# Splitting the mixer-time weight loads of a hybrid RWKV-7 / GLA / mixture-of-experts block into pieces of 32 partitions

## The chip, the cores and the metric

The kernel runs on one core of one Trainium2 chip. The metric is the device time of one execution in microseconds, the median of several runs. Times inside an execution are counted from the start of its span. Transfer sizes are given as the profile gives them: a load of "2048.0 KB" is 2.097 million bytes.

## The reference, cut to what matters

One layer works on 256 tokens of width 1024, all in fp32: RMSNorm, one input projection, two groups of heads (RWKV-7 time mixing and gated linear attention), one output projection `w_out` of 1024 x 1024, a residual, then a top-4-of-32 mixture of experts, a per-layer input embedding with a gate, and a final RMSNorm.

```python
h = h + jnp.concatenate([y_rw, y_gla], axis=-1) @ w_out[i]
u = rmsnorm(h, norm_ffn[i])
h = h + moe(u, w_router[i], b_router[i], w1[i], b1[i], w2[i], b2[i])
...
hgl = xb @ w1[e] + b1[e]                       # w1[e]: 1024 x 2048
act = (x_lin + 1.0) * (x_glu * jax.nn.sigmoid(SWIGLU_ALPHA * x_glu))
return (act @ w2[e] + b2[e]) * w_b[:, None]    # w2[e]: 1024 x 1024
```

Each expert has 8192 KB of `w1` and 4096 KB of `w2`. The kernel reads all 32 experts, 393,216 KB in all, and every byte of them comes from HBM once.

## The kernel before, in words

**Stages.** The engines first compute the input projection and the mixer (up to about 200 us), then the output projection, the router and the gathering of tokens (to 214 us), then a loop over 32 experts, two to a turn (even and odd), then a tail with the embedding gate and the final norm. An expert takes up to 64 tokens. On TensorE it is a `w1_stage` (64 matmuls against four chunks of `w1`) and a `w2_stage` (two chunks of `w2`, between which the previous expert is scattered and the next one gathered).

**Buffers.** `w1` goes into four buffers for even experts (`W1B[0]`, pieces of the `ring` tensor) and four for odd ones (`W1B[1]`, which are the tensors `lg`, `ka`, `bu` and `bkv` that the mixer uses before). `w2` goes into two buffers, `W2B`, also in `ring`. A chunk is 128 partitions x 16 KB, 2048 KB. `w_out` takes two transfers of that size, with runs of 4 KB.

**The queue of loads.** Nearly all loads are issued by SP, in one order written out by hand (lines 305 to 428). SP waits on a semaphore that says a buffer is free, issues a load, and goes on to the next wait, so that a wait that takes long holds up all that is written behind it. During the mixer this order is: `gla_norm` (line 353), the two halves of `w_out` (`load_wout`, line 349), the norm rows `rw_gn_w` and `rw_gn_b` (line 359), the first chunk of even `w1` (`load_w1(0, 0, 0)`), the first chunk of `w2` (`load_w2(0, 0)`), `x` again for the residual (line 365), `w1` chunks (odd, 0), (even, 1) and (odd, 3), the second `w2` chunk, the expert biases `b1` (line 375, 32 partitions x 8 KB), and `w1` chunks (even, 3), (odd, 1), (even, 2) and (odd, 2). ACT issues `p` and `w_ple` (lines 758 and 759) when the expert loop begins. From then on `stream` issues each further chunk as soon as TensorE has signalled that its buffer is used (`w1_used`, `w2_used`).

**Waits on the landings.** Every load adds 16 to its semaphore when it has landed. TensorE waits for `wout_in` and `wout2_in` before the output projection (lines 1722 and 1761), for `b1_in` ahead of `turn_b1` (line 1800; the transposes are on line 1797), and for `landed_e`, `landed_o` and `landed_2` in the two expert stages. DVE waits for `x_in` ahead of the residual (line 1069, the addition is on line 1071), POOL for `rows_in` (line 540, its next instruction is on line 542).

Of the kernel before, what the change touches and what calls it, by code (L numbers as in the profile page):

```python
# [25 lines left out]
P = 128  # L26
# [49 lines left out]
def hybrid_block(nc, x, p, norm_mix, w_in, shift_mu, rw_w0, rw_w2, rw_a0, rw_a2, rw_g2, rw_kk, rw_ka, rw_rk,  # L76
# [8 lines left out]
    with ExitStack() as ctx:  # L85
# [9 lines left out]
        def slot(i, n=1):  # L95
            return RING[:, i * SLOT_F:(i + n) * SLOT_F]
# [65 lines left out]
            return a.rearrange("p (h t) -> p h t", h=HP)  # L162

        HALF = (slice(0, 64), slice(64, 128))


        MT = slot(2, 2).rearrange("p (m w) -> p m w", m=16)
# [38 lines left out]
        W1B = ([slot(2 * c, 2) for c in range(W1C)], [LG[:, 0:4096], KA[:, :], BU[:, :], BKV[:, :]])  # L206
        W2B = [slot(8 + 2 * c, 2) for c in range(W2C)]
# [18 lines left out]
        def col(name, i, n=1):  # L226
# [3 lines left out]
        x_in, x1_in, vec_in, small_in, wout_in, wout2_in, rows_in, brow_in, out_done = (  # L230
            sem(s) for s in ("x_in", "x1_in", "vec_in", "small_in", "wout_in", "wout2_in", "rows_in", "brow_in", "out_done"))
        nm_in, lora_in = sem("nm_in"), sem("lora_in")
        win = [sem(f"win{i}") for i in range(7)]
        landed_e = [sem(f"landed_e{i}") for i in range(W1C)]
        landed_o = [sem(f"landed_o{i}") for i in range(W1C)]
        landed_2 = [sem(f"landed_2{i}") for i in range(W2C)]
# [62 lines left out]
        w1_v = w1.rearrange("a e (c q j) n -> a e c q (j n)", q=P, j=2)  # L299
        w2_v = w2.rearrange("a e (c q j) n -> a e c q (j n)", q=P, j=4)  # L300
# [5 lines left out]
        def _(sp):  # L306
# [3 lines left out]
            def load_cols(i, s, n, c0, w):  # L310
                dst = RING[:, s * SLOT_F:s * SLOT_F + KC * w].rearrange("p (k n) -> p k n", k=KC)
                sp.dma_start(dst, w_in[0, :, c0:c0 + w].rearrange("(k q) n -> q k n", q=P)).then_inc(win[i], 16)

            def load_w1(e, odd, c):
                sp.dma_start(W1B[odd][c], w1_v[0, e, c]).then_inc((landed_o if odd else landed_e)[c], 16)

            def load_w2(e, c):
                sp.dma_start(W2B[c], w2_v[0, e, c]).then_inc(landed_2[c], 16)  # L318

            load_cols(0, 0, 1, 3 * RW, 256)  # L320
            for name, k in VROWS[1:]:
                sp.dma_start(VEC[VAT[name]:VAT[name] + k, :], vec_src[name]).then_inc(vec_in, 16)
# [23 lines left out]

            def load_wout(first, s, signal):

                sp.dma_start(slot(s, 2).rearrange("p (k n) -> p k n", k=4),
                             w_out[0, first:first + 512, :].rearrange("(k q) n -> q k n", q=P)).then_inc(signal, 16)  # L350

            sp.wait_ge(tile_ps, 18)
            sp.dma_start(GLN, gla_norm[0].partition_broadcast(P)).then_inc(rows_in, 16)
# [4 lines left out]
            for r, src in enumerate((rw_gn_w, rw_gn_b)):  # L358
                sp.dma_start(GNWB[:, r, :], src[0].partition_broadcast(P)).then_inc(rows_in, 16)
            sp.wait_ge(gg_ps, 2)  # L360
            load_w1(0, 0, 0)
            sp.wait_ge(go_ps, 2)
            load_w2(0, 0)
            sp.wait_ge(wu_ps, 2)
            sp.dma_start(XB3, x.rearrange("a (t q) d -> q (a t) d", q=P)).then_inc(x_in, 16)
            sp.wait_ge(y_gla, 1)
            load_w1(1, 1, 0)
            sp.wait_ge(reff_ps, 1)
            load_w1(0, 0, 1)
            sp.wait_ge(bv_ok, 1)  # L370
            load_w1(1, 1, 3)
            sp.wait_ge(o_ps, 3)
            load_w2(0, 1)
            sp.wait_ge(ovar, 3)
            sp.dma_start(B1R[0:NE, :], b1[0]).then_inc(b1_in, 16)
            sp.wait_ge(wg_used, 1)
            load_w1(0, 0, 3)
            sp.wait_ge(yt_ps, 4)
            load_w1(1, 1, 1)
            sp.wait_ge(wout_used, 1)  # L380
            load_w1(0, 0, 2)
            sp.wait_ge(lg_ps, 3)
            load_w1(1, 1, 2)

            def stream(nb):

# [852 lines left out]
        def _(pe):  # L1239
# [110 lines left out]
            for grp in TOK_ORDER:  # L1350
# [12 lines left out]
                if grp == 7:  # L1363
                    for first in range(2):
                        for h in range(HP):
                            for c in range(2):
                                for q in range(2):
                                    j, tt = (q, q) if first == 0 else (1 - q, q)
                                    rj = HALF[j]
                                    ins = mm(bank(6 + tt)[rj, P * h + 64 * c:P * h + 64 * (c + 1)],  # L1370
# [23 lines left out]
            def mats(n, u):  # L1394
# [5 lines left out]
                if n >= 2:  # L1400
                    pe.wait_ge(mat_ok, n - 1)
                quarters = [(c, j, HALF[j], slice(P * t + 64 * c, P * t + 64 * (c + 1)), slice(64 * c, 64 * (c + 1)))
                            for c in range(2) for j in range(2)]
# [315 lines left out]
            pe.wait_ge(h_ok, 3)  # L1719
            read_out()  # L1720
            pe.wait_ge(yt_a, 2)
            pe.wait_ge(wout_in, 16)
            w_out_gla(0, (4,))
            pe.wait_ge(reff_ok, 2)
            pe.wait_ge(o_ps, 2)
# [32 lines left out]

            ms = RT8[3]
            pe.wait_ge(yt_a, 3)  # L1760
            pe.wait_ge(wout2_in, 16)
            w_out_rest(0, 0, range(4))
            turn_rwkv(1)
            w_out_rest(0, 1, range(4)).then_inc(wout_ps, 1)
# [89 lines left out]
            def w1_stage(i, h, odd, start=START, ple=None):  # L1854

                pe.wait_ge(xg_ok, i + 1)
                pe.wait_ge(t_ok, i * 2 + 1)

                on = landed_o if odd else landed_e
                pe.wait_ge(on[start], h * 16 + 16)  # L1860
                for k in range(KC):
                    if k % 2 == 0:
                        pe.wait_ge(on[k // 2], h * 16 + 16)
                    w = W1B[odd][k // 2][:, 2048 * (k % 2):2048 * (k % 2 + 1)]
                    for half in range(2):
                        if ple is not None and k == 0 and half == 1:
                            pe.wait_ge(pt_ok, 2 * ple + 2)
                        mm(bank(4 + half)[0:64, :], XG[:, k, :], w[:, 512 * half:512 * (half + 1)], k == 0, k == KC - 1, True)
                        ins = mm(bank(4 + half)[64:128, :], XG[:, k, :], w[:, FF + 512 * half:FF + 512 * (half + 1)], k == 0, k == KC - 1, True)
                        if k == KC - 1 and half == 0:  # L1870
                            ins.then_inc(h0_ps, 1)
                    if k % 2:
                        ins.then_inc(w1_used, 1)
# [8 lines left out]
            def w2_stage(i, h, odd, last=False, ple=None, held=0):  # L1882

                if last:
                    turn_back(i, 6)
                else:
                    pe.wait_ge(oh_ok, i + 2)
                    if held:
                        pe.wait_ge(pt_ok, held)
                    gather()  # L1890
                pe.wait_ge(hs0, i + 1)
                for c in range(KC):
                    if c == 4:
                        pe.wait_ge(hs1, i + 1)
                    ins = pe.transpose(bank(4 + c // 4)[:, P * (c % 4):P * (c % 4 + 1)], HS[:, P * c:P * (c + 1)], ID[:, :])  # L1895
                    if c % 4 == 3:
                        ins.then_inc(t_ps, 1)
                pe.wait_ge(ys_ok, i + 1)
                scatter(scattered)
                for k in range(KC):  # L1900
                    if k == 4 and not last:
                        pe.wait_ge(t_ok, i * 2 + 3)
                        turn_back(i, 4)
                        gather_turn(i + 1)
                        if ple == 0:
                            pe.wait_ge(ple_in, 32)
                            for n in range(2):
                                for t in range(TT):
                                    ins = pe.transpose(bank(5)[:, 256 * n + P * t:256 * n + P * (t + 1)], PX[:, t, P * n:P * (n + 1)], ID[:, :])
                            ins.then_inc(pt_ps, 1)  # L1910
                    if k % 4 == 0:
                        pe.wait_ge(act_ok, i * 2 + (k // 4 + 1))
                        pe.wait_ge(landed_2[k // 4], h * 32 + 16 * (odd + 1))
                    w = W2B[k // 4][:, 1024 * (k % 4):1024 * (k % 4 + 1)]
                    mm(bank(7)[0:64, :], ACTT[:, k, :], w[:, 0:512], k == 0, k == KC - 1, True)
                    ins = mm(bank(7)[64:128, :], ACTT[:, k, :], w[:, 512:1024], k == 0, k == KC - 1, True)
                    if k % 4 == 3:
                        ins.then_inc(w2_used, 1)
                pe.wait_ge(ohgt_ok, i + 2)
                if ple is not None:  # L1920
                    pe.wait_ge(pt_ok, 1)
                    ple_product(1, ple)
                    pe.wait_ge(xg_ok, i + 2)
                    ple_product(0, ple)
# [34 lines left out]
            def tail():  # L1959

                def raised(t):

                    for g in range(2):
                        pe.wait_ge(scaled, 4 + 2 * t + g)
                        turned(t, range(4 * g, 4 * g + 4), g if t else 4 + g)

                raised(0)
                pe.wait_ge(wout_in, 32)
                for n, (t, c, w, b) in enumerate(UNITS):
                    if n == 1:  # L1970
                        raised(1)
                    for k in range(KC):
                        if k % 4 == 0:
                            pe.wait_ge(ut_v, 12 + 2 * t + k // 4)
                        ins = mm(bank(b)[:, 0:w], UT3[:, k, P * t:P * (t + 1)], PLG[:, k, c:c + w], k == 0, k == KC - 1)
                    ins.then_inc(pg_ps, 1)
# [33 lines left out]
```

## Time and profile before

| | |
|---|---|
| median of 3 runs | 1161.89 us (1159.8 to 1163.87) |
| the profiled execution: its own time | 1160.67 us |
| its span | 1159.0 us |
| outside the span | 1.67 us |
| TensorE matmul busy | 1097.5 us (95%) |
| mean rate of the DMA engines over the span | 373 GB/s |

The profile is one execution of the program. Its page gives, among other things, the span in 40 equal slices of 29 us with the busy share of each engine in tenths, the granted clock of TensorE, and what the DMA engines moved in GB/s; the chain of work that ended last, followed back from the last instruction; and the DMA issues with their sizes and the median time from issue to landing. A matmul counts as busy while its operands wait in the pipeline, so that 95% is not a measure of how near TensorE is to its peak.

### The profile page before, as it was taken

The numbers are of one execution on the slowest core, as the hardware profiler recorded it, in microseconds if no ns is written. First come the engines' busy times: TensorE is split into PE (matmuls) and PEld (weight loads), VectorE is DVE, ScalarE is ACT, GpSimd is POOL, SyncE is SP. The second block draws the span as 40 slices with busy tenths as digits, with TensorE's granted clock in tenths as the row PEclk, the third lists the DMA queues.
The fourth block names the chain that finished last, engine by engine and source line by source line (L and its number), as shares of the span: only waits on it lengthen the run. The fifth ranks groups of instructions, "written<-read, shape, count | busy, mean of one in ns | idle before, by whom it ended". The sixth has DMA issues, their size and how long they took to land.

```text
span 1159.0 us, 16059 instructions
## 1 busy us (share of the span) xinstructions
PE 1097.5 (95%) x6367; PEld 492.2 (42%) x6368; DVE 317.4 (27%) x736; ACT 217.5 (19%) x397; POOL 54.5 (5%) x104
## 2 busy tenths in 40 slices
PE   8999889999999999999999999999999999999997
PEld 6876774433333333333333333333333333333334
DVE  3363454322222222222222222222222222222223
ACT  3233222211112111111111111112111111111124
POOL 8005220000000000000000000000000000000000
PEclk9999999899999999999999999999999999999999
DMA  9621178899999999999999999999999999999970
GB/s 335 206 82 52 52 286 343 357 427 426 431 428 429 429 428 429 428 429 428 428 429 429 428 429 428 430 427 429 430 429 428 429 428 428 429 428 428 428 317 38
DMA packets 42095, 432.21 MB, mean 373 GB/s; under 512 B 5364, under 2 KB 8808, under 8 KB 16936
## 3 DMA queue, kind: packets, MB, share of 16 engines
q1 hardware_dynamic: 41352, 430.10, 88.7%
q10 hardware_dynamic: 704, 1.58, 0.4%
q8 instruction: 26, 0.43, 0.2%
q14 instruction: 13, 0.11, 0.0%
HBM read 430.62 MB, written 1.05 MB: 372 GB/s over the span
## 4 chain that ended last, share of the span: by engine, by line
PE 56%; DMA 40%; issue 1%; POOL 1%; DVE 1%; ACT 1%; SPq 0%; DVEq 0%; POOLq 0%; ACTq 0%
PE ps L1241 52%; DMA ring<-in_w_dram 37%; DMA ring<-in_w_ple_gate_dram 2%; PE ps L1895 1%; PE ps L1822 1%; PE ps L1879 0%; DMA xb<-in_x_dram 0%; POOL xb L533 0%; PE ps L1743 0%; PE ps L1530 0%; ACT bu L662 0%; PE ps L1797 0%; SPq L318 0%; PE ps L1377 0%; POOL ring L518 0%
## 5 line engine op out<-in xcount | busy, mean ns | idle before, releaser
L1241 PE MATMUL ps<-ring,ay 128*64 128x512 f32 x1024 | 242.1, 616 | 37.2 <-DMA ring<-in_w_dram 36.2
L1241 PE MATMUL ps<-ring,gqk 128*64 128x512 f32 x1024 | 224.1, 595 | 2.8 <-DMA ring<-in_w_dram 2.6
L1156 DVE COPY t<-ps 128x512 f32<-128x512 f32 x32 | 22.1, 692 | 491.7 <-PE ps L1241 491.7
L1241 PEld LDWEIGHTS ps<-ring,ay 128*64 128x64 f32 x1024 | 72.5, 140 | 182.1 <-issue 132.6
L1241 PEld LDWEIGHTS ps<-ring,gqk 128*64 128x64 f32 x1024 | 79.0, 138 | 144.8 <-issue 140.2
L1241 PE MATMUL ps<-ring,bu 128*128 128x512 f32 (+1 forms) x240 | 88.2, 514 | 0.5 <-DMA ring<-in_w_ple_gate_dram 0.5
L766 ACT ACTIVATE t<-ps 128x512 f32<-128x512 f32 x32 | 19.1, 597 | 358.7 <-PE ps L1241 358.7
L1241 PE MATMUL ps<-bu,ring 128*128 128x256 f32 (+2 forms) x352 | 66.5, 354 | 1.2 <-DVE bu L840 1.2
L1241 PE MATMUL ps<-yb,ohgt 64*128 64x512 f32 x264 | 65.6, 615 | 0.8 <-ACT yb L781 0.8
L1241 PE MATMUL ps<-xb,oh 128*64 128x512 f32 x256 | 62.5, 607 | 0.0
L1241 PEld LDWEIGHTS ps<-bu,ring 128*128 128x128 f32 (+1 forms) x352 | 57.5, 182 | 9.9 <-DMA ring<-in_w_in_dram 1.4
L1241 PE MATMUL ps<-lg,gqk 128*64 128x512 f32 x256 | 57.9, 593 | 0.7 <-DMA ka<-in_w_dram 0.7
L1161 DVE TENSOR_TENSOR t<-ps,gqk 128x512 f32<-128x512 f32 x64 | 44.0, 687 | 53.4 <-PE ps L1895 53.3
L1241 PEld LDWEIGHTS ps<-ring,bu 128*128 128x128 f32 x240 | 43.8, 190 | 34.1 <-issue 30.5
L1241 PE MATMUL ps<-bkv,gqk 128*64 128x512 f32 x256 | 57.8, 592 | 0.0
L1241 PE MATMUL ps<-bu,gqk 128*64 128x512 f32 x256 | 57.8, 592 | 0.0
L1241 PE MATMUL ps<-ka,gqk 128*64 128x512 f32 x256 | 57.8, 592 | 0.0
L1122 DVE TENSOR_TENSOR gqk<-ps,vc 128x512 f32<-128x512 f32 x32 | 22.1, 692 | 122.8 <-PE ps L1822 122.8
L773 ACT ACTIVATE t<-ay 128x256 f32<-128x256 f32 x64 | 26.6, 416 | 90.3 <-DVE ay L1166 90.3
L781 ACT ACTIVATE yb<-ps 128x512 f32<-128x512 f32 x32 | 19.1, 597 | 125.3 <-PE ps L1241 125.3
L1895 PEld LDWEIGHTS ps<-id,t 128*128 128x128 f32 x256 | 27.4, 141 | 25.4 <-issue 25.1
L764 ACT ACT_TABLE_LOAD x28 | 35.9, 1283 | 2.5 <-issue 2.0
(359 smaller groups left out, 807.3 us busy)
## 6 DMA issues: line engine op xcount, KB each, us to landing
ring<-in_w_dram SPq DMA_DIRECT2D x128, 2048.0 KB, 24.6
lg<-in_w_dram SPq DMA_DIRECT2D x16, 2048.0 KB, 26.0
bkv<-in_w_dram SPq DMA_DIRECT2D x16, 2048.0 KB, 31.3
ka<-in_w_dram SPq DMA_DIRECT2D x16, 2048.0 KB, 28.2
bu<-in_w_dram SPq DMA_DIRECT2D x16, 2048.0 KB, 29.2
ring<-in_w_in_dram SPq DMA_DIRECT2D x5, 2048.0 KB, 20.1
ring<-in_w_out_dram SPq DMA_DIRECT2D x2, 2048.0 KB, 8.7
ring<-in_w_ple_gate_dram SPq DMA_DIRECT2D x1, 4096.0 KB, 28.1
```

Source lines behind the costliest of these rows:

```text
L764: act.activation(SM[:, 126:127], SM[:, 100:101], ACT.Sigmoid)
L766: act.activation(HS[:, 0:512].rearrange("p (j q) -> p j q", j=4), bank(4).rearrange("p (q j) -> p j q", j=4), ACT.Copy).then_inc(hs0, 1)
L773: act.activation(SIG[:, 4 * g:4 * g + 4], GLU[:, 4 * g:4 * g + 4], ACT.Sigmoid, scale=1.702).then_inc(sig_ok, 1)
L781: act.activation(YS, bank(7), ACT.Copy).then_inc(ys_ok, 1)
L1122: dve.tensor_tensor(XG.rearrange("p (h q) s -> p q h s", h=2), bank(6).rearrange("p (q h s) -> p q h s", q=4, h=2), col("norm_ffn", 0, 8). ...
L1156: dve.tensor_copy(HS[:, 512:1024].rearrange("p (j q) -> p j q", j=4), bank(5).rearrange("p (q j) -> p j q", j=4)).then_inc(hs1, 1)
L1161: dve.tensor_tensor(TP[:, cs].rearrange("p c (g s) -> p c g s", g=2), bank(4 + g).rearrange("p (c g s) -> p c g s", c=4, g=2), B1T[:, bass ...
L1241: return pe.matmul(out_, lhs, rhs, start=start, stop=stop, skip_group_check=shared)
L1822: ins = pe.transpose(bank(6)[:, P * q:P * (q + 1)], paired(XGR, q), ID[:, :])
L1895: ins = pe.transpose(bank(4 + c // 4)[:, P * (c % 4):P * (c % 4 + 1)], HS[:, P * c:P * (c + 1)], ID[:, :])
```

## The change

Each transfer of the mixer's time that fills a weight buffer is split in four transfers of 32 partitions (512 KB each) on the same semaphore. For the two halves of `w_out`, the first chunk of even `w1` and the first chunk of `w2`, SP waits before each of the last three pieces until the piece ahead has landed. The eight other chunks are issued as four pieces one after the other without a wait. TensorE's waits on the landings count the added increments. The loads of `stream`, and those of `x`, `b1` and the norm rows, stay as they are.

```diff
+        QUARTERS = tuple(slice(32 * i, 32 * i + 32) for i in range(4))
...
+            def first_w1(e, c, paced=False):
+                for n, q in enumerate(QUARTERS):
+                    if paced and n:
+                        sp.wait_ge((landed_o if e else landed_e)[c], 16 * n)
+                    sp.dma_start(W1B[e][c][q, :], w1_v[0, e, c][q, :]).then_inc((landed_o if e else landed_e)[c], 16)
+
+            def first_w2(c, paced=False):
+                for n, q in enumerate(QUARTERS):
+                    if paced and n:
+                        sp.wait_ge(landed_2[c], 16 * n)
+                    sp.dma_start(W2B[c][q, :], w2_v[0, 0, c][q, :]).then_inc(landed_2[c], 16)
...
             def load_wout(first, s, signal):
-                sp.dma_start(slot(s, 2).rearrange("p (k n) -> p k n", k=4),
-                             w_out[0, first:first + 512, :].rearrange("(k q) n -> q k n", q=P)).then_inc(signal, 16)
+                for n, q in enumerate(QUARTERS):
+                    if n:
+                        sp.wait_ge(signal, 16 * n)
+                    sp.dma_start(slot(s, 2).rearrange("p (k n) -> p k n", k=4)[q],
+                                 w_out[0, first:first + 512, :].rearrange("(k q) n -> q k n", q=P)[q]).then_inc(signal, 16)
...
-            load_w1(0, 0, 0)
+            first_w1(0, 0, True)
             sp.wait_ge(go_ps, 2)
-            load_w2(0, 0)
+            first_w2(0, True)
             sp.wait_ge(wu_ps, 2)
             sp.dma_start(XB3, x.rearrange("a (t q) d -> q (a t) d", q=P)).then_inc(x_in, 16)
             sp.wait_ge(y_gla, 1)
-            load_w1(1, 1, 0)
+            first_w1(1, 0)
...
```

The same replacement of `load_w1` by `first_w1` and of `load_w2` by `first_w2`, without `True`, follows for the six other `w1` chunks and the second `w2` chunk. On TensorE the waits become:

```diff
-            pe.wait_ge(wout_in, 16)
+            pe.wait_ge(wout_in, 64)
-            pe.wait_ge(wout2_in, 16)
+            pe.wait_ge(wout2_in, 64)
-                pe.wait_ge(on[start], h * 16 + 16)
+                pe.wait_ge(on[start], h * 16 + 64)
-                        pe.wait_ge(on[k // 2], h * 16 + 16)
+                        pe.wait_ge(on[k // 2], h * 16 + 64)
-                        pe.wait_ge(landed_2[k // 4], h * 32 + 16 * (odd + 1))
+                        pe.wait_ge(landed_2[k // 4], h * 32 + 16 * odd + 64)
-                pe.wait_ge(wout_in, 32)
+                pe.wait_ge(wout_in, 80)
```

## Rows read from the trace of the kernel before

**Rows 1.** Windows of the loop: us, busy time of the engines, PEclk, DMA share, GB/s
```profile
220.00:260.00 40.00, 39.84 (x192) 15.09 (x190) 10.73 (x27) 6.31 (x12) 0.00 (x0) 1.00 1.00 423
260.00:1110.00 850.00, 809.63 (x3788) 304.72 (x3786) 189.98 (x478) 128.85 (x235) 0.00 (x0) 0.99 1.01 428
```

**Rows 2.** The chain that ended last, in order of time: start, us, what
```profile
119.26 2.17 issue
...
155.74 2.03 issue
...
1095.31 28.06 DMA ring<-in_w_ple_gate_dram
```

**Rows 3.** Timeline of SP, the issues of the mixer's loads: start, us, queue, line
```profile
113.82 0.35 SPq L359 DMA_DIRECT2D bu<-in_rw_gn_w_dram  x1
...
142.92 0.33 SPq L315 DMA_DIRECT2D ring<-in_w_dram  x1
149.64 0.33 SPq L318 DMA_DIRECT2D ring<-in_w_dram  x1
...
177.37 0.33 SPq L375 DMA_DIRECT2D t<-in_b_dram  x1
...
203.74 0.33 SPq L315 DMA_DIRECT2D bu<-in_w_dram  x1
218.23 10.57 SPq L315 DMA_DIRECT2D ring<-in_w_dram  x4
```

**Rows 4.** Windows of 2 us, same columns: where the DMA engines idle
```profile
166.00:168.00 2.00, 2.00 (x51) 1.93 (x48) 0.59 (x2) 0.00 (x0) 0.00 (x0) 1.00 0.00 0
...
212.00:214.00 2.00, 2.00 (x9) 1.29 (x8) 0.53 (x1) 0.25 (x1) 0.00 (x0) 0.66 0.09 37
```

**Rows 5.** Windows around the transfer of `b1` (32 partitions), and behind it
```profile
186.50:190.00 3.50, 3.50 (x12) 1.72 (x11) 0.42 (x1) 0.38 (x1) 0.00 (x0) 1.00 0.93 272
190.00:197.00 7.00, 7.00 (x23) 3.61 (x22) 2.05 (x3) 1.97 (x5) 0.00 (x0) 1.00 1.01 426
...
186.50:187.00 0.50, 0.50 (x2) 0.19 (x1) 0.00 (x0) 0.00 (x0) 0.00 (x0) 1.00 1.11 229
187.00:187.50 0.50, 0.50 (x2) 0.19 (x1) 0.00 (x0) 0.00 (x0) 0.00 (x0) 1.00 0.80 197
```

**Rows 6.** Windows of 1 us: the 64-partition LoRA loads, then a 128-partition load
```profile
9.00:10.00 1.00, 0.00 (x0) 0.02 (x1) 0.62 (x2) 0.27 (x1) 0.87 (x3) 1.00 1.07 231
...
12.00:13.00 1.00, 1.00 (x6) 0.87 (x6) 0.61 (x2) 0.00 (x0) 0.80 (x4) 1.00 1.05 393
```

**Rows 7.** DMA issues of six windows: 142, 200, 203, 177, 214 (two): last column landing
```profile
ring<-in_w_dram SPq DMA_DIRECT2D x1, 2048.0 KB, 8.8
...
ring<-in_w_dram SPq DMA_DIRECT2D x1, 2048.0 KB, 7.5
...
bu<-in_w_dram SPq DMA_DIRECT2D x1, 2048.0 KB, 9.9
...
t<-in_b_dram SPq DMA_DIRECT2D x1, 256.0 KB, 12.8
...
t<-in_w_ple_dram ACTq DMA_DIRECT2D x1, 1024.0 KB, 6.3
ay<-in_p_dram ACTq DMA_DIRECT2D x1, 256.0 KB, 4.3
```

**Rows 8.** Timelines of POOL, DVE and PE: who uses what the loads bring
```profile
119.66 2.35 POOL L542 TENSOR_TENSOR ka<-ka,bu 128x1024 f32<-128x1024 f32 x1 [2.55 <-DMA bu<-in_rw_gn_b_dram]
...
146.39 1.27 POOL L546 TENSOR_TENSOR lg<-lg,ka 128x512 f32<-128x512 f32 x1 [14.97 <-ACT ka L701]
...
192.56 1.23 DVE L1071 TENSOR_TENSOR xb<-ps,xb 128x1024 f32<-128x1024 f32 x1 [3.01 <-PE ps L1241]
...
204.41 1.14 PE L1797 MATMUL ps<-id,t 32*128 32x32 f32 x8
...
214.34 1.94 PE L1241 MATMUL ps<-ring,gqk 128*64 128x512 f32 x8 [0.23 <-DVE gqk L1122]
```

More of the change, by code:

```diff
@@ L366, in _ @@
             sp.wait_ge(y_gla, 1)
-            load_w1(1, 1, 0)
+            first_w1(1, 0)
             sp.wait_ge(reff_ps, 1)
-            load_w1(0, 0, 1)
+            first_w1(0, 1)
             sp.wait_ge(bv_ok, 1)
-            load_w1(1, 1, 3)
+            first_w1(1, 3)
             sp.wait_ge(o_ps, 3)
-            load_w2(0, 1)
+            first_w2(1)
             sp.wait_ge(ovar, 3)
@@ L376, in _ @@
             sp.wait_ge(wg_used, 1)
-            load_w1(0, 0, 3)
+            first_w1(0, 3)
             sp.wait_ge(yt_ps, 4)
-            load_w1(1, 1, 1)
+            first_w1(1, 1)
             sp.wait_ge(wout_used, 1)
-            load_w1(0, 0, 2)
+            first_w1(0, 2)
             sp.wait_ge(lg_ps, 3)
-            load_w1(1, 1, 2)
+            first_w1(1, 2)
             def stream(nb):
```

## The prediction

> **What bounds the kernel now.** I read the page's slices and then two long windows [rows 1]: from 220 to 260 us the DMA engines move 423 GB/s at a busy share of 1.00, and from 260 to 1110 us 428 GB/s at 1.01. The expert loop keeps the DMA engines full from its first turn to its last. The chain that ended last, in order of time, agrees at its end: a wait of 28.06 us for the embedding gate's load, issued behind chunks that are still queued [rows 2]. That matmuls show as busy 95% of the time says little, since TensorE waits for chunks. So the end is the time at which the stream of loads begins to flow without a gap, plus its bytes at 428 GB/s, plus a tail. What the mixer does to the end, it does by moving that beginning.
>
> SP's timeline has the beginning: the first load of the stream is issued at 218.23 us, when TensorE has used the first chunk [rows 3]. Before it the DMA engines have slack: none of their time is used from 166 to 168 us, and a share of 0.09 from 212 to 214 us [rows 4]. All mixer-time loads have landed by 203.74 + 9.9 = 213.6 us [rows 3, 7]. A delay of the loads is free as long as it fits in those gaps; beyond them each us of DMA work costs one at the end.
>
> **What a load costs.** A whole 2048 KB load flows at 426 GB/s (the 7 us window behind 190 us [rows 5]): 2.097 MB / 426 = 4.92 us. Its landing took 8.8 us from the issue at 142.92 us and 7.5 us for the one at 200 us [rows 7]; so 2.6 to 3.9 us lie outside the flow. I take 3.2 us, half ahead of the data and half behind.
>
> The change replaces ten `w1`/`w2` chunks and two `w_out` halves by 48 transfers of 32 partitions. No 32-partition transfer of that size is in the trace; the nearest is `b1`, 32 partitions x 8 KB. While it passes, with full loads ahead of it and behind it, the rate falls to 229 and 197 GB/s in two windows of 0.5 us, with the DMA engines as busy as ever (share 1.11 and 0.80); behind it, it is 426 again [rows 5]. The two LoRA loads of 64 partitions each do the same early on: 231 GB/s at a share of 1.07, against 393 for the load of 128 partitions behind them [rows 6]. So narrow transfers take the engines' time without moving the bytes. Bounds: if narrowness cost nothing, a 512 KB piece takes 1.23 us. If the whole dip is charged to `b1`: from 186.5 to 190 us 272 GB/s moved 952 KB where 426 would have moved 1491, so 539 KB or 1.27 us were lost, on top of the 0.62 us that its 262 KB need: 1.9 us, 3.06 times. I take a factor of 2, since the two windows that `b1` fills stand at half of 426 and the remaining loss lies where it is mixed with whole loads. A piece is then 2.46 us, a chunk 9.84 us.
>
> The Trainium skill has a rule that speaks against this change: by its page "SBUF — State Buffer", section "Door 1: The DMA port swizzle", the rate depends on how many of 16 SBUF ports the partitions of one transfer reach, partitions 0 to 31 and 0 to 63 reach 8 of them, and two transfers to the two halves do not add up. It gives 189 against 328 GB/s at 1 MiB, a factor of 1.74, and 2 as the limit. By 1.74 the sum below would be about 12 us lower (eight chunks at 8.6 us, seven pieces at 2.1); by 2 it stands; by the row charged in full it would be some 50 us higher.
>
> **The change part by part, on SP's queue.**
>
> *The paced `w_out`.* Each half takes four pieces, one after the other: a step is 2.46 + 3.2 = 5.7 us (5.1 to 6.4). Behind the first half SP waits idle for over 30 us, so that one costs nothing. The second starts some 3 us ahead of the norm rows, which are issued at 113.82 us now [rows 3], and ends its issues 3 x 5.7 = 17 us later, at about 128 us; the norm rows go then, and for them waits POOL's line 542, which already ends a wait of 2.55 us at 119.66 us when they land [rows 8]. It would start near 134 us. What stands behind it on POOL is cover: before its second line 546 POOL waits 14.97 us, until 146.39 us [rows 8]. So nothing reaches TensorE; if that cover were gone it would cost up to 14 us in the mixer. `w_out` itself is used from about 169 us on: nothing.
>
> *The paced first chunks.* `w1` starts at 142.92 us [rows 3]; its last piece is issued 3 x 5.7 us later, at 160.0. The first `w2` piece follows at once, lands behind it at 160.0 + 5.7 + 2.5 = 168.2, and the last is issued at 168.2 + 2 x 5.7 = 179.6. These two chunks themselves are used after 214 us. Their price is what is queued behind on SP: `x`, the eight other chunks, `b1`. `x` is issued at 180.0 and its 1.05 MB pass by 179.6 + 1.6 + 2.5 + 2.5 = 186.2; it lands near 188 us, before DVE's line 1071 at 192.56 us [rows 8], with 5 us to spare.
>
> *The eight unpaced chunks.* Their buffers are free by then, except for the last two, and the later of these, issued at 203.74 us now [rows 3], is long free when its turn comes. Four chunks: 186.2 + 4 x 9.84 = 225.6. `b1` (issued at 177.37 us now [rows 3], 12.8 us to landing [rows 7]) costs 1.9: 227.5, landed near 229. TensorE needs it for line 1797 at 204.41 us [rows 8], and so stands idle some 24 us. Four more chunks: 227.5 + 39.4 = 266.9. TensorE restarts at 229, comes to the first expert 9.9 us later (204.41 to 214.34 now [rows 8]), near 239, has used two chunks by 247, and waits for (even, 2), the seventh of the eight, until about 259. From then the queue always has freed buffers, so the stream follows the mixer's loads without a gap.
>
> *ACT's two loads* (1280 KB, 3.1 us [rows 7]) pass ahead of the stream before and after; after, in time that counts: 266.9 + 3.1 = 270.0.
>
> *TensorE's wait counts* change by constants: nothing.
>
> **The sum.** The stream's data starts at 218.23 + 1.6 = 219.8 us before and at 270.0 after: +50.2 us. On the profiled execution's own 1160.67 us (span 1159.0 and 1.67 around it) that is 1210.9. The median shown is 1.2 us above that execution, within its runs' spread. I forecast 1210 us.
>
> **The rivals.**
>
> *Pieces that overlap (slower by less).* Pieces two and three of a chunk go to different halves of the partitions; if the engines get out of step, some write one half while others write the other, and a chunk takes between 5.7 and 8.4 us. At 7 us: eight times 2.84 = 22.7 us less, and some 5 us less in the paced pieces: 1183. For it: the share of 0.80 in one window of `b1` [rows 5]. Against it: nothing in the queue puts the engines out of step by a whole piece, and the LoRA loads, two halves queued one behind the other, did not add up to a full rate [rows 6]. 1163 to 1192 us.
>
> *Pieces slower than half (slower by more).* With the factor 3.06 the step is 7.0 us, `x` passes by 196.6, and the chunks take 15.05 us each: 196.6 + 8 x 15.05 + 1.9 + 3.1 = 322 us, 102 us late, 1263 us. For it: the whole dip of `b1` [rows 5]. It decides from a factor of about 2.3 (1228 us).
>
> *Pieces at the full rate (no change, or faster).* A step is 1.23 + 3.2 = 4.4 us; `w1` ends its issues at 156.1, `w2` at 170.5, `x` passes by 175.8, four chunks by 195.5, `b1` by 197.4 (landed ahead of 204.41), four more by 217.1, ACT's loads by 220.2 against 219.8 now: 1161 us. Here the mixer could also gain: TensorE stands 2.17 us at 119.26 and 2.03 us at 155.74 with nothing to wait for that the profile shows [rows 2], each time with a whole load in flight. If smaller, paced transfers end these stalls, TensorE frees the first chunk 4.2 us earlier; that becomes time only if the loads are through by then, so with the outside part at its low bound of 2.6 us a step (seven steps, 4 us): near 1157 us. Against it: the rates in rows 5 and 6.
>
> **How the numbers follow.** Half the rate, 1192 to 1228 us: 0.70. Overlap: 0.12. Slower than half: 0.08. Full rate: 0.10, of which 0.04 faster and 0.06 the same. A change of under 0.3% (3.5 us) can't be told from none here. So faster 0.04, same 0.06, slower 0.90. The range, 1186 to 1232 us, takes in the likeliest case and the near parts of its two neighbours; the bounds of the outside part (six steps x 0.65 = 4 us) lie within it.
>
> **What would show it.** Right: windows between 186 and 265 us near 213 GB/s at a full DMA share; the issue of `x` near 180 us and of the stream's first load no longer followed by data at once; one long wait of TensorE for `b1`, and one for chunk (even, 2); 428 GB/s from about 270 us on. POOL's line 542 late, with nothing behind it late. Wrong: 400 GB/s or more in these windows, a landing of a paced piece under 4 us, or a first expert near 214 us.

## The result, and the profile after

The change makes the kernel slower: 1201.7 us (median of 4 runs, 1200.54 to 1204.16) against 1161.25 us before, a ratio of 1.0349 with a 95% interval of 1.0323 to 1.0374. The forecast was 1210 us, 1186 to 1232. The profiled execution has a span of 1198.8 us, 39.8 us longer than the one before.

The page of the changed kernel: its slices of 30 us (matmul busy share, granted clock, DMA share, GB/s), and the small transfers among its DMA issues.

```profile
PE   8999995569999999999999999999999999999997
...
PEclk9999998679999999999999999999999999999999
...
DMA  9523379999999999999999999999999999999980
GB/s 338 186 48 69 91 175 210 213 293 428 428 429 429 428 429 428 428 429 429 429 429 429 429 428 428 429 429 428 429 429 429 429 428 429 429 428 428 428 343 36
...
ring<-in_w_dram SPq DMA_DIRECT2D x24, 512.0 KB, 29.8
ring<-in_w_out_dram SPq DMA_DIRECT2D x8, 512.0 KB, 4.6
```

From the tenth slice on the rate is that of before, 428 GB/s [rows 1]. The difference stands in slices seven to nine, 180 to 270 us: a DMA share of 9 tenths or more, with 210, 213 and 293 GB/s. The DMA engines are as busy as in the loop and move half as much. Windows of the changed kernel (columns as in [rows 1]; the last three are the granted clock, the DMA share and GB/s) show where this begins and ends:

```profile
180.00:185.00 5.00, 5.00 (x16) 2.46 (x15) 0.42 (x1) 0.38 (x1) 0.00 (x0) 1.00 1.00 210
205.00:210.00 5.00, 0.00 (x0) 0.00 (x0) 0.00 (x0) 0.00 (x0) 0.00 (x0) 0.50 1.01 213
...
178.00:259.00 81.00, 45.78 (x199) 21.80 (x201) 11.79 (x46) 10.58 (x22) 0.00 (x0) 0.73 1.01 217
265.00:270.00 5.00, 5.00 (x28) 2.01 (x26) 2.12 (x7) 0.38 (x1) 0.00 (x0) 1.00 1.02 434
```

For 81 us the queue moves 217 GB/s, and a few us behind the last narrow piece 434. At 428 GB/s the same bytes would have taken 41 us, so that 40 us are lost here.

The chain that ended last, between 140 and 220 us (start, us, what), tells how the queue came to be there so late:

```profile
140.23 4.34 DMA ring<-in_w_dram
144.59 4.33 DMA ring<-in_w_dram
148.94 4.68 DMA ring<-in_w_dram
153.99 6.77 DMA ring<-in_w_dram
160.78 4.57 DMA ring<-in_w_dram
165.37 4.31 DMA ring<-in_w_dram
...
178.17 41.66 DMA t<-in_b_dram
```

Six paced pieces, the landing of each releasing the next issue, then `b1`, which takes 41.66 us from issue to landing behind four narrow chunks, where it took 12.8 us before [rows 7]. `x` is issued at 170.05 us instead of 153.67 (SP's timeline, the changed kernel, then the one before):

```profile
170.05 0.57 SPq L381 DMA_DIRECT2D xb<-in_x_dram  x1
```

```profile
153.67 0.38 SPq L365 DMA_DIRECT2D xb<-in_x_dram  x1
```

Who waited for it all, in the timelines of POOL and TensorE (the release of the idle time in brackets):

```profile
130.87 2.36 POOL L558 TENSOR_TENSOR ka<-ka,bu 128x1024 f32<-128x1024 f32 x1 [13.82 <-DMA bu<-in_rw_gn_b_dram]
...
143.69 1.27 POOL L562 TENSOR_TENSOR lg<-lg,ka 128x512 f32<-128x512 f32 x1 [7.76 <-ACT ka L717]
...
219.88 1.16 PE L1813 MATMUL ps<-id,t 32*128 32x32 f32 x8 [21.69 <-DMA t<-in_b_dram]
...
230.85 7.09 PE L1257 MATMUL ps<-ring,gqk 128*64 128x512 f32 x32 [0.23 <-DVE gqk L1138]
249.72 9.12 PE L1257 MATMUL ps<-ring,gqk 128*64 128x512 f32 x32 [11.79 <-DMA ring<-in_w_dram]
```

POOL gets the norm rows 11 us later than before [rows 8], and still waits 7.76 us for ACT behind that: hidden. TensorE stands 21.69 us for `b1`, comes to the first expert at 230.85 us, uses two chunks and stands 11.79 us for chunk (even, 2).

One thing in this trace is better than before. TensorE's two stalls with nothing to wait for [rows 2] are gone: between 100 and 215 us none of 0.45 us or more is left. Its last work ahead of the wait for `b1` starts at 197.78 us where the same instruction started at 204.07 (the changed kernel, then the one before), so the mixer is 6.3 us shorter:

```profile
197.78 0.41 PE L1257 MATMUL ps<-rt,ay 128*128 128x32 f32 x2 [0.39 <-ACT ay L763]
```

```profile
204.07 0.41 PE L1241 MATMUL ps<-rt,ay 128*128 128x32 f32 x2 [0.39 <-ACT ay L747]
```

Nothing of it reaches the end, since the queue is late by more.

### The profile page after: what moved, and what is told of

Read it like the earlier page. It is cut to its first block, busy times and chain, and to the rows that moved or that the text cites. A ratio compares the mean times of both kernels' runs of the same rounds, so it can differ in the third digit from the quotient of the medians.

```text
span 1198.8 us, 16095 instructions
## 1 busy us (share of the span) xinstructions
PE 1103.6 (92%) x6367; PEld 492.7 (41%) x6368; DVE 317.1 (26%) x736; ACT 217.2 (18%) x397; POOL 54.4 (5%) x104
## 4 chain that ended last, share of the span: by engine, by line
DMA 48%; PE 47%; another core or an unknown queue 1%; POOL 1%; SPq 1%; issue 1%; ACT 1%; DVE 1%; POOLq 0%; DVEq 0%; ACTq 0%
PE ps L1257 44%; DMA ring<-in_w_dram 42%; DMA t<-in_b_dram 3%; DMA ring<-in_w_ple_gate_dram 2%; PE ps L1911 1%; PE ps L1838 1%; SPq L325 0%; DMA xb<-in_x_dram 0%; PE ps L1895 0%; POOL xb L549 0%; PE ps L1813 0%; SPq L319 0%; SPq L331 0%; ACT bu L678 0%
## 5 line engine op out<-in xcount | busy, mean ns | idle before, releaser
L1257 PE MATMUL ps<-ring,ay 128*64 128x512 f32 x1024 | 247.2, 627 | 41.2 <-DMA ring<-in_w_dram 40.3
L1257 PE MATMUL ps<-ring,gqk 128*64 128x512 f32 x1024 | 226.7, 600 | 14.6 <-DMA ring<-in_w_dram 14.4
L792 ACT ACTIVATE ohgt<-ps 128x256 f32<-128x256 f32 x32 | 12.3, 383 | 134.3 <-PE ps L1895 134.3
```

The lines of the kernel that those rows point to most:

```text
L792: act.activation(OHGT[:, :], bank(6 if last else 4)[:, 0:T], ACT.Copy).then_inc(ohgt_ok, 1)
L1257: return pe.matmul(out_, lhs, rhs, start=start, stop=stop, skip_group_check=shared)
```

## The experiments

Times are medians. Ratios are to the kernel before on the same chip, with a 95% interval; they can differ from the quotient of two medians in the third decimal. Line numbers differ from kernel to kernel. A `...` marks what is left out of an edit or a view.

**Pieces cut the other way.** All 48 transfers, their order and their waits stay, but each piece is 128 partitions x 4 KB.

```diff
-        QUARTERS = tuple(slice(32 * i, 32 * i + 32) for i in range(4))
+        QUARTERS = tuple(slice(1024 * i, 1024 * i + 1024) for i in range(4))
...
-                    sp.dma_start(W1B[e][c][q, :], w1_v[0, e, c][q, :])
+                    sp.dma_start(W1B[e][c][:, q], w1_v[0, e, c][:, q])
...
```

> The changed kernel with its quarters cut along the row: each piece is 128 partitions x 4 KB instead of 32 partitions x 16 KB, with the same 48 transfers, the same waits and the same counts. Partition span theory (a transfer of 32 partitions flows at half the rate): the rate between 170 and 205 us is back at 400 GB/s or more, a paced step falls from 4.4 to about 3.2 us, the mixer's loads are through before TensorE frees the first chunk, and the 6 us by which the mixer itself is shorter come out at the end: 1153 to 1159 us. Theory of the number of transfers (each of the 48 costs time of its own): near the changed kernel, 1195 to 1202 us. Theory of the waits (SP standing still is the price): 1185 to 1202 us.

Measured: 1161.17 us, ratio 1.0016 (1.0001 to 1.003). The whole loss is gone, so neither the count of transfers nor SP's waits caused it. The pieces' rows are shorter as well (4 KB for 16), but that is not the cause: a whole chunk has rows of 16 KB too, and flows at 428 GB/s. The expected gain on top, to 1153 to 1159 us, did not come. Its windows, and the end of its mixer in TensorE's timeline:

```profile
180.00:185.00 5.00, 5.00 (x16) 2.42 (x15) 0.42 (x1) 0.38 (x1) 0.00 (x0) 1.00 1.01 403
...
168.00:215.00 47.00, 45.26 (x191) 22.82 (x192) 19.15 (x57) 12.06 (x25) 0.00 (x0) 0.93 1.02 386
```

```profile
209.30 13.95 PE L1257 MATMUL ps<-ring,gqk 128*64 128x512 f32 x64 [0.23 <-DVE gqk L1138]
```

TensorE is at the first expert at 209.30 us, 5.0 us earlier than before [rows 8]. But a paced step took about 3.9 us and not 3.2 (SP issues the first chunk's four pieces in 12.15 us, the last 0.4 us of which are an issue), `x` was issued at 166.04 us and not near 161, and from 168 to 215 us the DMA engines are full without a gap, at 386 GB/s. The stream's first load is issued at 213.17 us, 5.1 us earlier than before, but stands behind this queue: the queue, not TensorE, then sets when its data starts.

**The paced four alone.** The eight other chunks are whole again.

```diff
-            first_w1(1, 0)
+            load_w1(1, 1, 0)
...
-                pe.wait_ge(on[start], h * 16 + 64)
+                pe.wait_ge(on[start], h * 16 + (16 if odd or start else 64))
...
```

> The changed kernel with the eight unpaced chunks whole again; the two halves of the output weight and the first chunk of each expert weight stay in paced pieces of 32 partitions. Partition span theory: x is still issued near 170 us, then 4 x 4.92 us, 1.9 us for b1 and 4 x 4.92 us follow, through at about 215 us, with ACT's loads at 218 against 220 before: 1156 to 1163 us. Theory of the waits: most of the 40 us stays, 1185 to 1202 us. Theory of the number of transfers: 16 of 48 pieces are left, a third of the loss, about 1173 us.

Measured: 1166.11 us, ratio 1.003 (1.0013 to 1.0048); of ten runs four lie between 1160.85 and 1162.22 and six between 1165.28 and 1168.2. The median lies in none of the three ranges expected. The profile is of the upper group. Its chain has three stalls of TensorE between 119 and 134 us again (`issue` is time in which TensorE waited for nothing that the profile shows), although the output weight goes in the same narrow paced pieces as in the changed kernel:

```profile
119.23 2.04 issue
...
126.29 1.01 issue
...
132.87 0.62 issue
```

With them the first paced chunk starts at 145.09 us instead of 140.23 and `x` is issued at 174.97 us, so the queue is through later than in the sum. So the paced part costs 0 to 7 us by itself, not 40; the lower group is where the partition span theory put it. That the stalls are what parts the two groups is likely but not shown, since no run of the lower group was profiled.

**The eight narrow chunks alone.** The four paced loads are whole again, and without waits.

```diff
-            first_w1(0, 0, True)
+            load_w1(0, 0, 0)
...
-            first_w2(0, True)
+            load_w2(0, 0)
...
```

> The changed kernel with the four paced loads whole again, and the eight others in four unpaced pieces of 32 partitions. Partition span theory: x goes at 153.7 us as before, the chunks take 9.84 us each from about 161 us on, through at 242 us and with ACT's loads at 245 against 220: 25 us slower than before, 1180 to 1190 us; the two stalls of TensorE near 119 and 156 us are back. Theory of the waits: no wait is left, 1158 to 1164 us. Theory of the number of transfers: two thirds of the loss, about 1188 us, which this run doesn't tell from the first.

Measured: 1191.21 us, ratio 1.0262 (1.0245 to 1.0279). That is 1.2 us above the range of the partition span theory and 3 us above what the theory of the number of transfers gave. No wait of SP's between pieces is left, and 30 of the 40 us are there; the next run tells the two theories apart.

**The same in halves of 64 partitions**, two pieces a chunk. The edit is shown against the run above; TensorE's counts follow.

```diff
-        QUARTERS = tuple(slice(32 * i, 32 * i + 32) for i in range(4))
+        QUARTERS = tuple(slice(64 * i, 64 * i + 64) for i in range(2))
...
```

> As the run with only the eight chunks narrow, but in two pieces of 64 partitions instead of four of 32. Partition span theory (both sizes reach the same half of what 128 partitions reach): the same time within 3 us, and the same 210 GB/s. Theory of the number of transfers: half as many pieces, half the loss, about 12 us less than that run. If the rate went with the count of partitions, 64 would already be at full rate or at twice that of 32.

Measured: 1191.13 us, ratio 1.0251 (1.0233 to 1.0268): the same as with 32. Windows of the run with 32 partitions, then of the one with 64:

```profile
190.00:195.00 5.00, 5.00 (x16) 2.33 (x15) 0.42 (x1) 0.38 (x1) 0.00 (x0) 1.00 1.00 210
260.00:265.00 5.00, 5.00 (x26) 1.66 (x24) 0.00 (x0) 2.08 (x3) 0.00 (x0) 1.00 1.01 426
```

```profile
190.00:195.00 5.00, 5.00 (x16) 2.46 (x15) 0.42 (x1) 0.38 (x1) 0.00 (x0) 1.00 1.00 210
260.00:265.00 5.00, 5.00 (x26) 1.72 (x24) 0.97 (x5) 2.06 (x3) 0.00 (x0) 1.00 1.01 426
```

Half as many transfers of twice the size, and the same 210 GB/s. The rate depends neither on the count of pieces nor on whether a piece has 32 partitions or 64. The Trainium skill's page "SBUF — State Buffer", section "Door 1: The DMA port swizzle", says that 64 partitions reach no more SBUF ports than 32, and these two runs agree to the digit. Its table has 189 against 328 GB/s at 1 MiB, a factor of 1.74, and 2 as the limit. In the queue that stays full here it is 210 against 428 GB/s, that limit. What the runs show is that a piece within one half of the partitions moves half the rate. No run moved 64 partitions taken from both halves, so that the ports of SBUF are the reason, and not the piece's smaller stretch of HBM, is the page's account and not shown here.

**TensorE's wait for `b1` taken away.** In the changed kernel, GpSimd issues `b1` on its own queue behind the same wait.

```diff
-            sp.wait_ge(ovar, 3)
-            sp.dma_start(B1R[0:NE, :], b1[0]).then_inc(b1_in, 16)
...
+            pool.wait_ge(ovar, 3)
+            pool.dma_start(B1R[0:NE, :], b1[0]).then_inc(b1_in, 16)
...
```

> The changed kernel with the load of b1 issued by GpSimd on its own queue, after the same wait, so that it no longer stands behind four narrow chunks. TensorE's wait of 21.7 us for b1 goes. Theory of the queue (the end is set by when the narrow chunks are through, and the wait for b1 lies in that shadow): TensorE comes to the first expert near 210 us, waits instead for chunk (even, 2) until about 249 us, and the time stays within 3 us of the changed kernel, 1198 to 1204 us. Theory of the wait (TensorE's idle time is the price): about 20 us less, 1180 us.

Measured: 1203.85 us, ratio 1.0385 (1.0365 to 1.0405): within 3 us of the changed kernel, and no gain. TensorE's timeline of this run:

```profile
208.25 7.09 PE L1257 MATMUL ps<-ring,gqk 128*64 128x512 f32 x32 [0.23 <-DVE gqk L1138]
253.86 8.55 PE L1257 MATMUL ps<-ring,gqk 128*64 128x512 f32 x32 [38.52 <-DMA ring<-in_w_dram]
```

It is at the first expert 22.6 us earlier than in the changed kernel and then stands 38.52 us for chunk (even, 2) instead of 11.79. The idle time moved; the end did not. It is the queue.

**Wide pieces without any wait.** As the first experiment, with the waits between pieces taken out.

```diff
-                    if paced and n:
+                    if False and n:
...
```

> All twelve loads in four pieces of 128 partitions x 4 KB, and no wait between any. Partition span theory: the rate is that of whole loads, the queue is as early as before, 1158 to 1163 us. If it is the pieces themselves that end TensorE's stalls near 119 and 156 us, these are gone and the time is 1154 to 1158 us; if it is the pacing, they are back.

Measured: 1161.11 us, ratio 1.0008 (0.9998 to 1.0019), and stalls of 1.88 us at 119.14 and 2.88 us at 154.27 are back. Cutting a load in four wide pieces changes nothing that can be measured, good or bad.

**What the mixer can gain.** Three kernels start from the one before and take from the change only its idea of fewer loads in flight. The first paces the output weight, in wide pieces; the second issues the first `w2` chunk, whole, behind `w1` chunk (odd, 3) as well; the third has the second edit alone.

```diff
-                sp.dma_start(slot(s, 2).rearrange("p (k n) -> p k n", k=4),
-                             w_out[0, first:first + 512, :].rearrange("(k q) n -> q k n", q=P)).then_inc(signal, 16)
+                for n in range(4):
+                    if n:
+                        sp.wait_ge(signal, 16 * n)
+                    sp.dma_start(slot(s, 2).rearrange("p (k n) -> p k n", k=4)[:, n],
+                                 w_out[0, first:first + 512, :].rearrange("(k q) n -> q k n", q=P)[:, n]).then_inc(signal, 16)
...
```

```diff
-            sp.wait_ge(go_ps, 2)
-            load_w2(0, 0)
...
             load_w1(1, 1, 3)
+            sp.wait_ge(go_ps, 2)
+            load_w2(0, 0)
```

> The kernel before with one part of the change alone, and that in wide pieces: both halves of the output weight in four paced pieces of 128 partitions; all chunks whole and unpaced. If a whole load in flight causes TensorE's stall near 119 us and pieces one at a time don't, TensorE frees its first chunk 2 us earlier, and since the mixer's loads had 3.5 us of slack the end comes 1 to 2 us earlier: 1158 to 1160 us. If the stall doesn't depend on it, no change.

> As the run with only the output weight paced in wide pieces, and the first w2 chunk (whole) issued behind w1 chunk (odd, 3), near 171 us instead of 149.6. It fills the 6 us in which the DMA engines idle about 167 us, and takes one load out of flight near 156 us. If that load causes the stall there, the mixer is up to 6 us shorter than before and the end up to 4 us earlier, 1156 to 1159 us, with the mixer's loads now ending last; if x or the next chunk causes it, no change from the other run.

> The kernel before with one thing changed: the first w2 chunk, whole, is issued behind w1 chunk (odd, 3). The output weight is whole and unpaced as before. If a load in flight causes each of TensorE's stalls by itself, the one near 119 us (2.0 us) stays and the one near 156 us (2.6 us, and the slow clock behind it) goes: the mixer is some 4 us shorter than before, 1157 to 1159 us, about 2 us more than the run with both edits. If the two edits only work together, 1160 to 1162 us.

Measured: the output weight alone 1160.09 us, ratio 0.9992 (0.9983 to 1.0001), which is not clear of no change; both 1155.2 us, 0.995 (0.9937 to 0.9964); the later `w2` alone 1157.76 us, 0.9971 (0.9961 to 0.9982). One of the nine executions of the last took 2884.98 us, for which nothing here gives a cause; the ratio leaves it out. The second lies 0.8 us under the range expected for it, the third within its range. The stalls in the three chains, in that order:

```profile
122.81 0.49 issue
152.99 2.62 issue
```

```profile
122.83 0.49 issue
```

```profile
119.25 2.19 issue
```

Each edit takes away its own stall; where the output weight is paced, a small one of 0.49 us stands at 122.8 us instead. Behind the stall near 156 us the granted clock also falls, to 0.50 (the lower of its two levels, 1.2 GHz); with both edits it stays at 1.00 there (the kernel before, then the one with both edits, GB/s at the end and the granted clock two columns ahead of it):

```profile
158.00:160.00 2.00, 2.00 (x36) 1.83 (x36) 0.91 (x2) 0.00 (x0) 0.00 (x0) 0.69 1.13 457
160.00:162.00 2.00, 2.00 (x44) 2.00 (x42) 1.23 (x3) 0.00 (x0) 0.00 (x0) 0.50 0.97 412
```

```profile
158.00:162.00 4.00, 4.00 (x109) 3.87 (x108) 1.68 (x4) 0.00 (x0) 0.00 (x0) 1.00 0.68 287
```

In the kernel before it falls to 0.50 behind the stall near 119 us too (122 to 124 us), but with the later `w2` alone that same stall leaves it at 1.00. With both edits TensorE is at the first expert at 208.70 us instead of 214.34, the first load of the stream is issued at 212.58 instead of 218.23, and the span is 1153.4 instead of 1159.0 us: 5.6 us each time. Here the mixer's gain does reach the end, because no load is made late or narrow.

The last kernel is the fastest one with the output weight in paced pieces of 32 partitions:

```diff
-                    sp.dma_start(slot(s, 2).rearrange("p (k n) -> p k n", k=4)[:, n],
+                    sp.dma_start(slot(s, 2).rearrange("p (k n) -> p k n", k=4)[32 * n:32 * n + 32],
...
```

> As the fastest run so far (output weight paced in wide pieces, first w2 chunk later), but with the output weight in paced pieces of 32 partitions, as the change has it. Partition span theory: narrow pieces cost only where loads queue behind them, and here nothing does; the norm rows go 3 us later and lie under POOL's wait: the same time within 1 us, 1154 to 1157 us. If narrow pieces cost something wherever they stand, 1158 us or more.

Measured: 1155.18 us, ratio 0.9964 (0.9949 to 0.998). The median is that of the wide pieces: in most runs narrow pieces cost nothing where nothing queues behind them. But four of the twelve runs lie at 1160.07 to 1161.5 us, where the kernel before is, and eight at 1153.63 to 1156.86; all five runs with wide pieces lie at 1154.44 to 1155.25. The profile is of the lower group. The run with the paced four alone has the same narrow output weight and also falls in two groups. Whether narrow pieces bring the upper group back, or five runs were too few to meet it, is not shown.

## Why the prediction was right, point by point

- **The bound** was right: 428 GB/s from the tenth slice on in both kernels, and a difference that is that of the stream's beginning: its data starts at about 259.5 us against 219.8 before, and the span is 39.8 us longer. The own-queue run shows it best: 22.6 us of TensorE's idle time taken away, and no gain.
- **Half the rate** was right: 210 to 213 GB/s in the windows of narrow pieces alone against a forecast of 213, and 217 over the 81 us with ACT's loads in them. Charging `b1`'s whole dip to it (3.06 times) would have been wrong: among narrow pieces no factor above 2 shows. What the rest of that dip was is not shown; it stood between whole loads. The 2 was a choice between bounds of 1 and 3.06, made from two windows of 0.5 us, and it held. From the issue of the last paced piece to the end of the narrow loads it forecast 266.9 + 3.1 - 179.6 = 90.4 us; measured, by the windows, about 259.5 - 169.7 = 89.8.
- **The paced step** is the mis-sized term: 5.7 us forecast, 4.31 to 4.68 measured (and 6.77 against 8.2 for the piece that stands behind another). I took 3.2 us outside the flow, that is before and after the data moves, from whole loads; a piece of 32 partitions has 4.34 - 2.46 = 1.9 us. Six waits sum to 29.0 us and not 36.7. With the 2.7 us by which the first piece is issued earlier (140.23 instead of 142.92 us, since TensorE's stall near 119 us is gone, which the sum did not have), `x` goes at 170.05 and not 180.0, and the end at +40 and not +50 us.
- **What hides what** was right: POOL's line late by 11 us without a follower, `x` in time, and TensorE standing for `b1` (21.69 us, forecast 24) and for chunk (even, 2) (until 249.72 us, forecast 259) in the queue's shadow.
- **The rivals.** Pieces of different halves did not overlap: the windows from 180 to 215 us stand at 210 to 213 GB/s. The full rate did not come. The gain that this rival needed, the end of TensorE's stalls, was real, and with the clock behind them larger than the 4.2 us that I gave it (6.3 us); in the changed kernel the queue's 40 us bury it. But I had both stalls with a whole load in flight, and that holds for the one at 155.74 us only: from 119.3 to 121.4 us, in the middle of the other, the DMA engines of the kernel before move nothing (0 GB/s).

The parts do not add up: 30 us for the eight narrow chunks alone, 0 to 7 us for the paced four alone, 40 us together. A likely reason is that each alone first uses up the same idle time of the DMA engines ahead of 218 us [rows 4]; no run separates that.

## What to carry to other kernels

Split a load along the row and not over the partitions: here transfers of 32 or 64 partitions kept the DMA engines busy (share 1.00) and moved half the bytes (210 against 428 GB/s), and four of them in a row did not make up for it. When a later stage is bound by bytes, ask of each edit ahead of it only when that stage's first byte moves; an engine's idle time in its shadow is no price, and its gain no gain. A load that is not needed yet can be put into a later gap of the queue: in this kernel that, without any pacing of the chunks, was worth 3 us, and 5 us with the output weight paced in wide pieces, though that pacing alone gained nothing measurable.

## What the runs showed of the hardware that was not expected

TensorE stalls of 1.9 to 2.9 us in dense stretches of 64x64 matmuls come and go with the order of the loads. The page lists a queue of 26 instruction packets, 0.43 MB, beside the loads. The Trainium skill's page "Runtime: NRT & Kernel Launch", section "Instruction fetch mechanics", says that an engine's sequencer fetches its next block of instructions by DMA and that this is mostly hidden. The traces show that here it is not always hidden. Between 100 and 215 us the twelve traces have 20 stalls of TensorE of 0.45 us or more with nothing to wait for, and each ends 2.3 to 2.9 us after an instruction packet passes the DMA engines. In the kernel before such packets pass some 6 us apart (twelve between 100 and 172 us), so that 20 out of 20 is not chance, although no row says for which engine a packet is. That the stalls are late fetches is thus well supported. The second and the ninth packet after 100 us pass at 119.0 and 155.4 us in the kernel before, whose stalls end at 121.42 and 157.77 us; with both edits they pass at 116.6 and 150.0 us, and neither stall is there.

Why a packet is late stays open, since no row shows when it was asked for. In the changed kernel the second packet comes at 116.0 us, just ahead of a narrow piece of the output weight. In the run with the paced four alone the DMA engines are idle from 114.3 to 116.4 us, such a piece follows, and the packet comes at 118.4 us and the stall with it. So if loads hold a packet back, one narrow piece is enough.

A wide piece of a chunk took longer outside its flow than a narrow one: 3.9 - 1.23 = 2.7 us against 1.9. The rows of the wide one are 4 KB where those of the narrow one are 16 KB. The pieces of the output weight have rows of 4 KB both ways: they land in 3.6 us wide and 4.6 us narrow, by the same estimate 2.4 and 2.1 us outside the flow. So at equal rows the difference is smaller (0.3 us for 0.8); what makes the rest was not tried.
